# gMLP input bias added in PSUM by a product of bias rows with the root mean square, and GELU read from PSUM

### Which function is being tuned?

```python
def rms_norm(x, g):
    y = x * lax.rsqrt(jnp.mean(x * x, axis=-1, keepdims=True) + EPS)
    return y * g

def gmlp_mixer(h, w_in, b_in, ln_g, ln_b, w_s, b_s, w_out):
    z = jax.nn.gelu(h @ w_in + b_in)          # 1024 -> 6144
    u, v = z[..., :E], z[..., E:]             # E = 3072
    v = layer_norm(v, ln_g, ln_b)
    ...                                       # spatial product sv of v
    return (u * sv.reshape(B, S, E)) @ w_out

# layer 0: h += gla(rms_norm(h)); h += swiglu(rms_norm(h))     (second half: stage f0)
# layer 1: h += gmlp(rms_norm(h)) (stage m); h += swiglu(...)  (stage f1); then a last rms_norm
```

### Which lines change?

The bias rows are no longer spread. For stage `m`, GpSimd computes the root mean square (`root_ms` = mean square x nrstd) and lays it and its rounding rest out as columns; TensorE turns them into rows; ScalarE multiplies them, for each panel, by a column that picks the bias row (`pick_bias`). One more product of 128 rows per panel adds bias x rms to the panel in PSUM, so that GELU on ScalarE, with scale nrstd, reads PSUM directly (`gate_panel`). The 14 other rows are spread by products whose table has 128 rows (the last 32 are zero), with a broadcast column as the stationary operand instead of a one-hot made by GpSimd. The `v` panels use four banks.

```diff
-SPREAD = [... 12 entries of "bias" among 26 ...]
+SPREAD = [... the 14 entries of "ln_g", "ln_b" and "final" ...]
...
-        row_parts = place("row_parts", PHASE_AT + 68 * KB, [2 * ROWS, BANK], FR)
-        one_hot = place("one_hot", PHASE_AT + 70 * KB, [2 * ROWS, 3, P], FR)
+        row_parts = place("row_parts", PHASE_AT + 68 * KB, [P, BANK], FR)
+        row_pick = place("row_pick", PHASE_AT + 70 * KB + 256, [P, ROWS], FR)
...
+            def bias_product(k, last):
+                pe.wait_ge(bias_picked, k + 1)
+                pe.matmul(ps[:, gated_bank(k), :], bias_pick[:, k % 4, :], row_parts[:, :], start=False, stop=last
+                          ).then_inc(biased, 1)
...
+                if phase == "m":      # end of first_panels
+                    pe.wait_ge(root_made, 3)
+                    pe.transpose(ps[:, 7, 0:P], f32(root_parts[:, :]), ident[:, :]).then_inc(root_turned, 1)
...
-                    pe.matmul(ps[:, 7, :], one_hot[:, n % 3, :], row_parts[:, :], start=True, stop=True).then_inc(row_spread, 1)
+                    pe.matmul(ps[:, 7, :], row_pick[:, row:row + 1].to_broadcast([P, P]), row_parts[:, :], start=True,
+                              stop=True).then_inc(row_spread, 1)
...
-                        wait(pe, biased, k - 1)
+                        if k >= 4:
+                            pe.wait_ge(gelu_done, k - 3 if k < EJ else k - 1)
...
+                        if k == 2:
+                            bias_product(0, True)
+                            bias_product(1, True)
+                        features_product(phase, st.units[phase, item, j], BANK, gated_bank(k), range(KT // 2, KT - 1))
+                        bias_product(k, False)
+                        features_product(phase, st.units[phase, item, j], BANK, gated_bank(k), range(KT - 1, KT))
...
+            def pick_bias(k):
+                wait(act, biased, k - 3)
+                nc.scalar.activation(bias_pick[:, k % 4, :], root_rows[:, :], ACT.Copy, scale=pick[:, 1, k:k + 1]
+                                     ).then_inc(bias_picked, 1)
+            def gate_panel(k):
+                ...
+                nc.scalar.activation(v[:, half(k)] if k < EJ else hid[:, (k - EJ) % 3, :], ps[:, gated_bank(k), :],
+                                     ACT.Gelu_apprx_tanh, scale=nrstd[:, TURN["m"] - 1:TURN["m"]]).then_inc(gelu_done, 1)
...
-                nc.vector.scalar_tensor_tensor(out=silu[:, k % 2, :], in0=ps[:, 2 + k % 2, :], scalar=nrstd[:, n - 1:n],
-                                               in1=row_at("bias", k), op0=ALU.mult, op1=ALU.add).then_inc(biased, 1)
...
-                nc.gpsimd.tensor_copy(one_hot[:, n % 3, :], pick[:, row:row + 1].to_broadcast([2 * ROWS, P])
-                                          ).then_inc(one_hot_done, 1)
+                    nc.gpsimd.tensor_tensor(root_ms[:, :], nms[:, n - 1:n], nrstd[:, n - 1:n], ALU.mult
+                                            ).then_inc(root_made, 1)
+                    nc.gpsimd.tensor_copy(root_parts[:, 0:2 * ROWS], root_ms[:, 0:1].to_broadcast([P, 2 * ROWS])
+                                          ).then_inc(root_made, 1)
+                    nc.gpsimd.tensor_tensor(root_parts[:, 2 * ROWS:3 * ROWS], root_ms[:, 0:1].to_broadcast([P, ROWS]),
+                                            f32(root_parts[:, 0:ROWS]), ALU.subtract).then_inc(root_made, 1)
```

More of the change, by code:

```diff
@@ L96 @@
 ROWS = 32
[L97 to L105, removed]
+SPREAD = [("ln_g", 0, ("f0", "u", 1, "after")), ("ln_b", 0, ("f0", "u", 2, "after")),
+          ("ln_g", 1, ("f0", "u", 3, "after")), ("ln_b", 1, ("f0", "u", 4, "after"))]
+SPREAD += [("ln_g", 2, ("m", "u", 1, "in")), ("ln_b", 2, ("m", "u", 1, "after")),
[3 rows of a table added]
            ("final", 0, ("f1", "d", 0, "after")), ("final", 1, ("f1", "d", 1, "after"))]
@@ L222, in build_program @@
         tick = place("tick", SMALL + 608, [P, 1])
-        PHASE_AT = SMALL + 640
+        root_ms = place("root_ms", SMALL + 640, [P, 1])
+        PHASE_AT = SMALL + 672
         X_AT = RAW_AT + GLA_SLOTS * 8 * KB
@@ L273, in build_program @@
         result = place("result", PHASE_AT + 26 * KB, [P, D])
-        b_in = place("b_in", PHASE_AT + 34 * KB, [P, 3, BANK])
+        root_rows = place("root_rows", PHASE_AT + 34 * KB, [P, P])
+        bias_pick = place("bias_pick", PHASE_AT + 35 * KB, [P, 4, P], FR)
+        root_parts = place("root_parts", PHASE_AT + 37 * KB, [P, P], FR)
         ln_g = place("ln_g", PHASE_AT + 40 * KB, [P, 2, BANK])
@@ L282, in build_program @@
         ws_lo = place("ws_lo", PHASE_AT + 64 * KB, [P, GROUPS, P], FR)
-        row_stage = place("row_stage", PHASE_AT + 56 * KB, [2 * ROWS, BANK])
-        row_parts = place("row_parts", PHASE_AT + 68 * KB, [2 * ROWS, BANK], FR)
-        one_hot = place("one_hot", PHASE_AT + 70 * KB, [2 * ROWS, 3, P], FR)
-        pick = place("pick", SMALL, [2 * ROWS, ROWS])
+        row_stage = place("row_stage", PHASE_AT + 56 * KB, [3 * ROWS, BANK])
+        row_parts = place("row_parts", PHASE_AT + 68 * KB, [P, BANK], FR)
+        pick = place("pick", PHASE_AT + 70 * KB, [P, 2, ROWS])
+        row_pick = place("row_pick", PHASE_AT + 70 * KB + 256, [P, ROWS], FR)
         junk = place("junk", PHASE_AT + 48 * KB, [P, D])
@@ L325, in build_program @@
             sem(n) for n in ("silu_done", "hid_done", "ht_turned", "ht_hi_done", "ht_lo_done"))
[L326 to L329, removed]
+        rows_ld, row_hi_done, row_lo_done, rows_padded, row_picked, row_spread, row_kept = (
+            sem(n) for n in ("rows_ld", "row_hi_done", "row_lo_done", "rows_padded", "row_picked", "row_spread",
+                             "row_kept"))
+        root_zero, root_made, root_turned, root_kept, bias_picked, biased = (
+            sem(n) for n in ("root_zero", "root_made", "root_turned", "root_kept", "bias_picked", "biased"))
+        gelu_done, v_stat, mv_done, v_ms, v_rstd = (
+            sem(n) for n in ("gelu_done", "v_stat", "mv_done", "v_ms", "v_rstd"))
         vn_scaled, vn_shifted, vn_hi_done, vn_lo_done, sp_ready, gated = (
@@ L385, in row_at, with gated_bank @@
                 return final_gain[:, half(i)]
-            return b_in[:, i % 3, :] if kind == "bias" else (ln_g if kind == "ln_g" else ln_b)[:, i % 2, :]
+            return (ln_g if kind == "ln_g" else ln_b)[:, i % 2, :]
+        def gated_bank(k):
+            return 2 + (k % 4 if k < EJ else k % 2)
         def wait_row(eng, kind, i):
@@ L798, in _, with features_product @@
             second_halves([(u, mixed(u)) for u in out_units[2:]], 1)
-            def features_product(phase, units, width, bank, tiles):
+            def features_product(phase, units, width, bank, tiles, ends=True):
                 out = ps[:, bank, 0:width]
@@ L810, in features_product @@
                     mm = product(pe, out, a_hi[:, kt, :], a_lo[:, kt, :], panel(w_hi(u), width)[:, kt % per, :],
-                                 panel(w_lo(u), width)[:, kt % per, :], kt == 0, kt == KT - 1)
+                                 panel(w_lo(u), width)[:, kt % per, :], kt == 0, ends and kt == KT - 1)
                     if kt % per == per - 1:
                         mm.then_inc(unit_used, 1)
+            def bias_product(k, last):
+                pe.wait_ge(bias_picked, k + 1)
+                pe.matmul(ps[:, gated_bank(k), :], bias_pick[:, k % 4, :], row_parts[:, :], start=False, stop=last
+                          ).then_inc(biased, 1)
             def first_panels(phase, order):
@@ L825, in first_panels @@
                 features_product(phase, b, BANK, 3, range(0, KT // 2))
-                features_product(phase, a, BANK, 2, range(KT // 2, KT))
-                features_product(phase, b, BANK, 3, range(KT // 2, KT))
+                features_product(phase, a, BANK, 2, range(KT // 2, KT), phase != "m")
+                features_product(phase, b, BANK, 3, range(KT // 2, KT), phase != "m")
+                if phase == "m":
+                    pe.wait_ge(root_made, 3)
+                    pe.transpose(ps[:, 7, 0:P], f32(root_parts[:, :]), ident[:, :]).then_inc(root_turned, 1)
             def rows_of(phase, item, j):
@@ L858, in spread @@
                     n = SPREAD_AT[step]
-                    pe.wait_ge(row_lo_done, 1)
-                    pe.wait_ge(one_hot_done, n + 1)
+                    if n == 0:
+                        pe.wait_ge(row_lo_done, 1)
+                        pe.wait_ge(rows_padded, 1)
+                        pe.wait_ge(row_picked, 1)
+                    kind, i, _ = SPREAD[n]
+                    row = ROW_AT[kind] + i
                     wait(pe, row_kept, n)
-                    pe.matmul(ps[:, 7, :], one_hot[:, n % 3, :], row_parts[:, :], start=True, stop=True).then_inc(row_spread, 1)
+                    if n == SPREAD_BEFORE["m"]:
+                        pe.wait_ge(root_kept, 1)
+                    pe.matmul(ps[:, 7, :], row_pick[:, row:row + 1].to_broadcast([P, P]), row_parts[:, :], start=True,
```

(81 more changed lines are left out.)

### What does the profiler show before the change?

The page is one execution under the profiler, slowest core; times in us unless marked ns, Lnnn a source line. Parts: engine busy times, 40 slices in busy tenths (PEclk is TensorE's granted clock), DMA queues, the critical chain, the costliest instruction groups (busy, mean ns, idle before and its releaser), DMA issues.

```text
span 515.9 us, 6150 instructions; the slowest of 8 cores (512.3 to 515.9 us)
## 1 busy us (share of the span) xinstructions
PE 486.1 (94%) x2316; PEld 389.0 (75%) x2316; DVE 416.5 (81%) x372; ACT 351.1 (68%) x367; POOL 94.3 (18%) x83
## 2 busy tenths in 40 slices
PE   1989999999999889999999989989999999999995
PEld 1777888878898667777778767767778778778883
DVE  4567778756695679998988799998999889898873
ACT  4566777838553649777776598777877389777741
POOL 0123231143300017125100032324220010000000
PEclk9989999999999989999999999989999999999998
DMA  7992463766954869999999999998898889999701
GB/s 220 303 333 75 148 177 129 265 194 159 338 186 163 279 236 309 343 345 345 341 345 333 305 340 340 339 333 267 283 294 298 293 270 335 356 342 341 264 0 42
DMA packets 22702, 136.82 MB, mean 265 GB/s; under 512 B 2688, under 2 KB 3216, under 8 KB 8080
## 3 DMA queue, kind: packets, MB, share of 16 engines
q1 hardware_dynamic: 22432, 135.76, 78.8%
q0 software_dynamic: 240, 0.66, 0.5%
HBM read 135.89 MB, written 0.52 MB: 264 GB/s over the span
## 4 chain that ended last, share of the span: by engine, by line
PE 46%; DVE 22%; issue 22%; ACT 4%; DMA 3%; POOL 1%; SPq 1%; POOLq 0%; DVEq 0%; ACTq 0%
DVE low L417 13%; PE ps L437 13%; PE ps L439 13%; PE ps L438 13%; DMA xt_raw<-xt 3%; PE ps L696 1%; PE ps L862 1%; DVE silu L1402 1%; PE ps L739 1%; SPq L496 1%; DVE xs_lo L1187 1%; DVE a_lo L1369 1%; PE ps L843 1%; ACT a_hi L1090 1%; ACT xs_hi L915 1%
## 5 line engine op out<-in xcount | busy, mean ns | idle before, releaser
L417 DVE TENSOR_TENSOR low<-raw,high 128x2048 fp32r<-128x2048 f32 x114 | 261.9, 2336 | 3.3 <-ACT high L412 3.3
L412 ACT ACTIVATE high<-raw 128x2048 fp32r<-128x2048 f32 x114 | 215.4, 1910 | 17.6 <-PE ps L439 17.6
L437 PE MATMUL ps<-high,a_hi 128*128 128x512 f32 (+1 forms) x352 | 140.7, 400 | 14.7 <-DVE low L430 10.8
L439 PE MATMUL ps<-high,a_lo 128*128 128x512 f32 (+1 forms) x352 | 135.9, 386 | 0.0
L438 PE MATMUL ps<-low,a_hi 128*128 128x512 f32 (+1 forms) x352 | 135.5, 385 | 0.0
L437 PEld LDWEIGHTS ps<-high,a_hi 128*128 128x128 f32 x352 | 67.3, 191 | 33.6 <-DVE low L430 11.8
L439 PEld LDWEIGHTS ps<-high,a_lo 128*128 128x128 f32 x352 | 67.2, 191 | 13.5
L438 PEld LDWEIGHTS ps<-low,a_hi 128*128 128x128 f32 x352 | 67.6, 192 | 11.7
L1559 POOL CAST one_hot<-pick 64x128 fp32r<-64x128 f32 x26 | 39.7, 1533 | 89.9 <-PE ps L862 89.9
L437 PE MATMUL ps<-high,ht_hi 128*128 128x512 f32 x136 | 54.9, 404 | 0.7 <-DVE ht_lo L1428 0.7
L438 PE MATMUL ps<-low,ht_hi 128*128 128x512 f32 x136 | 53.8, 395 | 0.0
(11 more groups left out here) (175 smaller groups left out, 634.0 us busy)
## 6 DMA issues: line engine op xcount, KB each, us to landing
raw<-w SPq DMA_DIRECT2D x114, 1024.0 KB, 9.6
raw<-w SPq DMA_DIRECT2D x8, 512.0 KB, 10.7
xt_raw<-xt SPq DMA_DIRECT2D x7, 512.0 KB, 9.3
xr<-x SPq DMA_DIRECT2D x7, 512.0 KB, 4.5
xr<-x SPq DMA_DIRECT2D x7, 256.0 KB, 4.8
xt_raw<-xt SPq DMA_DIRECT2D x2, 256.0 KB, 5.9
h<-x SPq DMA_DIRECT2D x1, 512.0 KB, 17.4
mask_stage<-level_masks SPq DMA_DIRECT2D x1, 512.0 KB, 13.6
```

Of the source, the lines that this page charges most:

```text
L412: nc.scalar.activation(w_hi(u), w_raw(u), ACT.Copy).then_inc(hi_done, 1)
L417: nc.vector.tensor_tensor(w_lo(u), w_raw(u), f32(w_hi(u)), ALU.subtract).then_inc(lo_done, 1)
L437: pe.matmul(out, s_hi, m_hi, start=first, stop=False)
L439: return pe.matmul(out, s_lo, m_hi, start=False, stop=last)
```

### How long did it take before?

| what | value |
|---|---|
| time, median of 3 | 519.57 us (519.34 to 535.61) |
| the profiled execution's own time | 517.71 us |
| its span, slowest core (the cores) | 515.9 us (512.3 to 515.9) |
| PE / DVE / ACT / POOL busy | 486.1 / 416.5 / 351.1 / 94.3 us |
| L1559, POOL one_hot (one for each spread) | x26, 39.7 us busy |
| L1402, DVE bias | x12, 737 ns at least, 740 median |
| L1171 + L1165, ACT waiting for the bias | 6.1 + 3.7 us |
| DMA, slices of 240 to 280 us | 341 to 345 GB/s |

### Faster or slower?

New time over old: 0.9867, so faster.

The changed kernel takes 513.32 us (median of 4 runs, 512.73 to 514.52) against 520.19 for the kernel before: a ratio of 0.9867, 95% interval 0.9842 to 0.9892, or 6.9 us less, which is 1.3%. 509.5 had been forecast.

A forecast was written before the change was run, and what follows sets the result against it. The prediction took TensorE to bound the kernel where the change acts. Spreads -10.1, first bias stop -1.3, transpose and GpSimd wait +1.2 summed to -10.2 us, near 509.4; it predicted 509.5 us, range 505.5 to 515.

The forecast's parts named there:

- A spread costs 0.62 us, and 0.23 with 128 rows: On TensorE, a 64-row spread takes 0.62 us in place of a 0.23 us step; with 128 rows it should cost 0.23.
- TensorE bounds the kernel where the change acts: TensorE is busy all through 360 to 400 us, so what leaves its order shortens the time if the weights keep up.
- nothing was counted for VectorE's 8.9 us: VectorE loses 12 x 0.74 = 8.9 us of bias work; it was taken not to bound, so no gain was counted.
- a full 10.1 us for 26 spreads: On TensorE, 14 spreads plus 12 bias products replace 26 spreads: 26 x (0.62 - 0.23) = 10.1 us less.
- The wait for the root: In stage m, TensorE waits for GpSimd's three small operations behind nrstd; 0.8 us was put on it.
- The time to spare: In stage m, nrstd is ready at 298.34 us and TensorE wants the results of the three operations at 301.2.
- The stop of 1.3 us for the first bias: TensorE's stop for the bias of the first panels goes, 1.3 us less.
- the way to 532 us: Each bias product finds its pick behind ScalarE's 1.9 us cuts: 23 us of stops against 10 gained; over 2% slower 0.03.
- Late weights: In f0, where the DMA already runs at 344 GB/s, faster TensorE may meet late weights, taking back one to three microseconds.
- the forecast's sum of -10.2 us: All terms for the whole kernel: -10.1 - 1.3 + 1.2 = -10.2 us, near 509.4.
- + 0.4: The added transpose, put at about 0.4 us.

### Why the prediction came near, and where it was wrong

**The main cause.** The kernel is 6.9 us faster (ratio 0.9867, 0.9842 to 0.9892) because two things were done together. The products that spread rows no longer stop TensorE (0.62 us each with 64 rows, 0.23 with 128), and VectorE lost its 8.9 us of bias, without which the first was worth nothing in stage m. With the tables of the kernel before padded to 128 rows and nothing else changed, the kernel took 520.4 us, as long as before, and stage m 119.6 us against 119.4. With VectorE's bias left out of that padded kernel as well, and the panels in four banks, stage m took 112.0. And with 12 operations of the bias's shape put back on VectorE in the changed kernel, stage m went from 116.7 to 120.9 us. What the relief of VectorE would be worth alone was not run; the changed kernel with its 14 spreads at 64 rows again took 518.1 us, still a little less than before (ratio 0.9954, 0.9938 to 0.9969). A good part of the gain was then given back at one new stop, where TensorE waits for GpSimd to make the root mean square: 3.3 us of the whole time.

**"A spread costs 0.62 us, and 0.23 with 128 rows": right.** It was read from two neighbouring starts and one restart. In the kernel with padded tables the gaps were gone, though its one-hots and its waits on semaphores had stayed. With 64-row spreads put back into the changed kernel the gaps were back at 0.39 us a spread, with no one-hot there, and the 14 of them cost 4.8 us of the whole time. The Trainium skill, page TensorEngine Tiling (Array Packing), section Key Properties, says that a change of tiling mode drains TensorE; section Available Configurations of that page lists modes of 128, 64 and 32 rows. The traces agree for 64 rows (0.39 us for one product between 128-row ones). Bias products of 96 rows ran at the step of 0.23 us, and the kernel with them took 513.6 us.

**"TensorE bounds the kernel where the change acts": the step that failed.** It rested on TensorE's busy time of 40 out of 40 us in one stretch, which is a sum of overlapping matmuls. In the same line VectorE stands at 37.8 of 40, and over the whole of stage m it is busy 114.6 of 119.4 us. From it followed that nothing was counted for VectorE's 8.9 us, and a full 10.1 us for 26 spreads. With only the spreads mended, f0 gave 1.7 us and f1 0.8, and stage m, with 17 of the 26, gave nothing. There TensorE reached one spread 2.5 us earlier and started it at the same time, 51.8 us after the start of m: it waited 4.0 us instead of 1.5 for ScalarE's copy of a gain row, which stands behind work that waits for VectorE.

**The wait for the root: right in kind, too small.** 0.8 us was put on TensorE's wait for the three small operations by which GpSimd makes the root. The time to spare was read rightly: TensorE arrives 2.9 us after the factor 1/rms is ready. But the three operations took 1.75, 2.19 and 2.16 us, each ending within 0.1 us after a cut of VectorE beside it, and were done only 6.3 us after that factor. TensorE stood 3.5 us longer than a step, and on core 0 the clock granted behind the stop added 1.6 us: 5.1 in place of 0.8. With the root taken from an earlier stage, so that it lies ready, the kernel took 510.0 us, 3.3 less. On core 0 stage m became 4.0 us shorter and not 5.1, as 1.2 us turned into a longer wait at the gain row. The forecast of 509.5 is close to what the change would have brought had this chain been ready in time.

**The other terms.** The stop of 1.3 us for the first bias did go. ScalarE's picks of the bias rows never made TensorE wait, so the way to 532 us, on which each bias product queues behind a cut of ScalarE, was not taken. In f0, 2.6 us came on core 0 of the 3.4 that four spreads at 0.23 us in place of seven at 0.62 would give (with the padding alone, 1.7 of 2.7). Late weights had been named as the risk there. From 200 to 240 us of the kernel before the DMA moved 340 GB/s, and VectorE was busy 39.9 of the 40 us; no run tells the one from the other. That stays open.

So the forecast's sum of -10.2 us had 4.3 us too little for one stop, of which 3.3 showed in the whole time. The error on VectorE did not add to it, and that was luck and not insight. Leaving the root's wait out, the other terms sum to -10.1 - 1.3 + 0.4 = -11.0 us, and with the root ready early the kernel was some 10 us faster than before (ratio 0.9808, 0.9784 to 0.9832). The same change took away the work of VectorE that would have kept this gain from arriving in stage m, and the prediction gave that work no part in it.

### What carries over to other kernels?

Before a saving on one engine is counted in full, set each engine's busy time beside the length of the stage. Here VectorE, busy 96% of stage m and with waits in its order, held the stage, while TensorE showed 40 of 40 us busy in a stretch of it by overlapping matmuls. When two engines are that close, a saving on one of them may not arrive; a run with that saving alone tells it. And a new chain of tiny operations in front of a product in program order must be timed from rows of that engine under load (here GpSimd's steps on 32 to 64 columns took about 2.2 us each, as long as a cut of VectorE), or started so early that its time does not matter.

### What did the runs show of the hardware?

- One 64-row product between 128-row products costs 0.39 us more than a 128-row one (three steps of 1.08 us together instead of 0.69). A 96-row one costs nothing more: its steps are 0.23 us.
- On core 0 of the changed kernel a stop of 3.7 us on TensorE in a dense stretch was followed by steps of 0.43 us, the clock's lower level (1.2 of 2.4 GHz, granted clock 0.50): 8 matmuls took 3.45 us instead of 1.84. In the kernel with padded spreads the 4.4 us step at the gain row was followed by steps of 0.43 us too, until 345.9 us. But the slow steps do not always come. The same stop of 3.7 us stands on all 24 cores of the profiles of the changed kernel, of that with 64-row spreads and of that with 96-row bias products, and on 5 of these cores the 12 matmuls after it kept the step of 0.23 us.
- A small GpSimd operation that reads SBUF and meets a cut on VectorE ended only when the cut ended. In the changed kernel the root's three operations end at 297.38, 299.64 and 301.87 us, the cuts beside them at 297.33, 299.54 and 301.78 (each some 2.3 us long). The timeline of VectorE and GpSimd of the kernel with the early root, core 0, shows it beside an operation that meets no cut:

```profile
200.77 2.33 DVE L423 TENSOR_TENSOR low<-raw,high 128x2048 fp32r<-128x2048 f32 x1
201.03 2.17 POOL L1611 TENSOR_TENSOR root_parts<-root_ms,root_parts 128x32 fp32r<-128x32 f32 x1
203.02 0.74 DVE L1497 SCALAR_TENSOR_TENSOR hid<-ps,nrstd,silu 128x512 f32<-128x512 f32 x1
203.15 0.20 POOL L1619 CAST row_pick<-pick 128x32 fp32r<-128x32 f32 x1
```

That is 2.17 us for 32 columns beside a cut, and 0.20 us for a copy of as many columns beside an operation that reads one operand from PSUM. That very copy (`row_pick`) took 1.87 us in the changed kernel with 64-row spreads, where it ran beside a cut that ended at 198.82 us, and it ended at 198.90. A memset of `root_parts`, which reads nothing, took 0.20 us beside a cut in the kernel with the early root. The Trainium skill, page GPSIMD Engine Reference, section Key points, says that GpSimd shares its SBUF interfaces with VectorE and contends with VectorE instructions that read two SBUF inputs, as a cut does. The traces agree, with 1.87 against 0.20 us for one and the same copy. What the chain would take without any cut beside it was not run.
